# Norm gains loaded as single rows, tile squares ahead of the transposes, and a later first weight request, in a hybrid attention layer

## The edit

The two gain arrays are no longer loaded as 128 x 2048. One row of each (8 KB) is loaded first of all; TensorE multiplies a column of ones (one partition) with it in fp32, 512 columns at a time, into the four `pmo` banks, and VectorE copies each bank into the repeated array (`spread`). The slots at the beginning go from N0 N1 T0 N2 N3 T1 T2 T3 to N0 N1 N2 N3 T0 T1 T2 T3. Tiles 2 and 3 are transposed into `pmo` banks, and the second half of tile 3 is evicted by ScalarE. The first half of the first weight group is requested once tile 2 has landed (before: at once), the second half once tile 3 has, as before. Convolution steps 16 to 21 move from the evictions of the last `a` group to behind the transposes of tiles 10 and 11. In chunk 0 of the second part the eight squares for chunk 1 move from the V slots into the K slots of heads 3 to 6, and the sum and root of chunk 1 from head 4 to head 7.

```diff
--- before.py
+++ after.py
@@ -1,4 +1,6 @@
 from contextlib import ExitStack
+
+import itertools
 
 import numpy as np
 import ml_dtypes
@@ -119,7 +121,7 @@
                 out.append(("FN", j - 1))
         elif slot[0] == "V":
             _, i, cg, part = slot
-            if part == 7 and cg in (0, 2) and n + 1 < NCH:
+            if part == 7 and cg in (0, 2) and 1 <= n and n + 1 < NCH:
                 out.append(("SQ", 8 * (n + 1) + 2 * i + cg // 2))
             if n >= 3 and n % 2 == 1:
                 g = (n - 3) // 2
@@ -137,7 +139,9 @@
                 out.append(("Z",))
             if (h, part) == (3, 7):
                 out.append(("FA",))
-            if (h, part) == (4, 7) and n + 1 < NCH:
+            if n == 0 and 3 <= h <= 6 and part in (1, 5):
+                out.append(("SQ", 8 + 2 * (h - 3) + part // 5))
+            if (h, part) == ((4, 7) if n > 0 else (7, 3)) and n + 1 < NCH:
                 out.append(("RS", n + 1))
     while u < nt:
         out.append(("T", u))
@@ -283,6 +287,8 @@
             xb = [at(f"xb_{i}", [128, D], F32, A_WV + 8192 * i) for i in range(4)]
             g_rep = at("grep_1", [128, D], F32, A_X0 + 8192)
             mg_rep = at("mgrep_1", [128, D], F32, A_WK + 20480)
+
+            grow = [at("grow_1", [128, D], F32, A_XP), at("mgrow_1", [128, D], F32, A_V + 8256)]
             hb = [at(f"hb_{i}", [128, D], BF16, A_X1 + 4096 * i) for i in range(4)]
             acc = at("acc_1", [128, 4, 1024], F32, A_X1)
             ycT = at("ycT_1", [128, 4, 1024], BF16, A_X1)
@@ -315,6 +321,16 @@
             pSm = [ps(p2, f"pSm_{i}", [128, 512], F32) for i in range(2)]
 
             pTt = [pT, [pSm[i][:].bitcast(BF16).rearrange("p (a b) -> p a b", b=128) for i in range(2)]]
+
+            def tbank(t, half):
+
+                if t in (2, 3):
+                    return pmo[2 * (t - 2) + half][:].bitcast(BF16).rearrange("p (a b) -> p a b", b=128)
+                return pTt[t % 2][half]
+
+            def on_scalar(t, half):
+                return t % 2 == 0 or (t, half) == (3, 1)
+
             uflat = uext[:].rearrange("p c j t -> p (c j t)")
             d_xb = [sem(f"d_xb{i}") for i in range(4)]
             d_convw, d_wpw, d_grep, d_mg, d_ident = sem("d_convw"), sem("d_wpw"), sem("d_grep"), sem("d_mg"), sem("d_ident")
@@ -327,6 +343,7 @@
             s_omm, s_oevA, s_oevV = sem("s_omm"), sem("s_oevA"), sem("s_oevV")
             s_cv, s_lsq, s_ls, s_lv, s_lrt = sem("s_cv"), sem("s_lsq"), sem("s_ls"), sem("s_lv"), sem("s_lrt")
             s_u2, s_mvone = sem("s_u2"), sem("s_mvone")
+            s_gbm, s_gbe = sem("s_gbm"), sem("s_gbe")
             s_ms, s_mex, s_mpv, s_mrec, s_ym = sem("s_ms"), sem("s_mex"), sem("s_mpv"), sem("s_mrec"), sem("s_ym")
 
             NTL = 12
@@ -348,7 +365,9 @@
 
             def tr_evac(t, half):
 
-                return (s_trA if t % 2 == 0 else s_trV), (t // 2) * 2 + half + 1
+                act = on_scalar(t, half)
+                n = sum(on_scalar(*v) == act for v in itertools.product(range(NTL), range(2)) if v <= (t, half))
+                return (s_trA if act else s_trV), n
 
 
             groups = WGROUPS
@@ -375,7 +394,7 @@
                         for qc in range(3 if kind in "ab" else 2):
                             put(kind, wi, ct, qc)
 
-            oslots += [("N", 0), ("N", 1), ("T", 0), ("N", 2), ("N", 3), ("T", 1), ("T", 2), ("T", 3), ("N", 4), ("N", 5)]
+            oslots += [("N", 0), ("N", 1), ("N", 2), ("N", 3), ("T", 0), ("T", 1), ("T", 2), ("T", 3), ("N", 4), ("N", 5)]
 
 
 
@@ -414,7 +433,7 @@
                     if t == 1:
                         oslots.append(("FV", fv))
                         fv += 1
-            oslots += [("T", 10), ("T", 11), ("CV", 22, 110)]
+            oslots += [("T", 10), ("T", 11), ("CV", 16, 110)]
             for wi in range(4, 16):
                 kind = groups[wi][0]
                 n0 = len(oslots)
@@ -530,12 +549,11 @@
                     if t >= 4:
                         e.wait_ge(s_h, t - 3)
                     if t == 0:
+                        e.dma_start(out=grow[0][0:1, :], in_=g_rep_d[0:1, :]).then_inc(d_grep, 16)
+                        e.dma_start(out=grow[1][0:1, :], in_=mg_rep_d[0:1, :]).then_inc(d_mg, 16)
+                    if t == 1:
                         e.dma_start(out=ident[:], in_=ident_d).then_inc(d_ident, 16)
                     e.dma_start(out=xb[t % 4][:], in_=tile_src(t)).then_inc(d_xb[t % 4], 16)
-                    if t == 0:
-                        e.dma_start(out=g_rep[:], in_=g_rep_d).then_inc(d_grep, 16)
-                    if t == 7:
-                        e.dma_start(out=mg_rep[:], in_=mg_rep_d).then_inc(d_mg, 16)
                 e.dma_start(out=convw[:], in_=convw_d).then_inc(d_convw, 16)
                 e.dma_start(out=convp[:], in_=convp_d).then_inc(d_convw, 16)
                 e.dma_start(out=g_col[:], in_=g_col_d).then_inc(d_gcol, 16)
@@ -565,6 +583,7 @@
                 def load_x0(a):
                     e.dma_start(out=xT[0][:, a:a + 8, :], in_=xT_d[0, :, a:a + 8, :]).then_inc(d_xT[0], 16)
 
+                e.wait_ge(d_xb[2], 16)
                 load_half(0, 0)
                 e.wait_ge(d_xb[3], 16)
                 load_half(0, 1)
@@ -584,6 +603,13 @@
                     load(wi)
 
             def p2_tensor(e):
+                e.wait_ge(s_cst, 1)
+                for b in range(2):
+                    e.wait_ge((d_grep, d_mg)[b], 16)
+                    for n in range(4):
+                        if b == 1:
+                            e.wait_ge(s_gbe, n + 1)
+                        e.matmul(out=pmo[n][:], lhsT=ones_f[0:1, :], rhs=grow[b][0:1, n * 512:(n + 1) * 512], start=True, stop=True).then_inc(s_gbm, 1)
                 for slot in oslots:
                     if slot[0] == "T":
                         t = slot[1]
@@ -591,11 +617,13 @@
                             e.wait_ge(d_ident, 16)
                         e.wait_ge(s_h, t + 1)
                         for half in range(2):
-                            if t > 1:
-                                e.wait_ge(*tr_evac(t - 2, half))
+                            if t in (2, 3):
+                                e.wait_ge(s_gbe, 8)
+                            elif t > 3:
+                                e.wait_ge(*tr_evac(t - 4 if t < 6 else t - 2, half))
                             for kk in range(8):
                                 k = half * 8 + kk
-                                inst = e.transpose(out=pTt[t % 2][half][:, kk, :], in_=hb[t % 4][:, k * 128:(k + 1) * 128], identity=ident[:])
+                                inst = e.transpose(out=tbank(t, half)[:, kk, :], in_=hb[t % 4][:, k * 128:(k + 1) * 128], identity=ident[:])
                             inst.then_inc(s_tr, 1)
                     elif slot[0] == "MS":
                         a = slot[1]
@@ -639,9 +667,11 @@
                                 e.wait_ge(d_w[t], 16 * wfill[wi])
                         if mi >= 4:
                             e.wait_ge(*ev_of[mi - 4])
+                        elif mi == 0:
+                            e.wait_ge(s_gbe, 8)
                         if kind == "b" and qc < 2:
                             e.wait_ge(*tr_evac(4 * qc + 2, 1))
-                            e.wait_ge(*tr_evac(4 * qc + 3, 1))
+                            e.wait_ge(*tr_evac(4 * qc + 3, 0))
                         if kind == "b" and qc == 2:
                             e.wait_ge(*tr_evac(8, 1))
                             e.wait_ge(*tr_evac(9, 1))
@@ -668,6 +698,8 @@
                                                 start=(ci == 0), stop=(ci == 3))
                         else:
                             for k in range(16):
+                                if kind == "b" and qc < 2 and k == 8:
+                                    e.wait_ge(*tr_evac(4 * qc + 3, 1))
                                 if kind in MOVING and first_use and k == 8:
                                     e.wait_ge(d_w[1], 16 * wfill[wi])
                                 if kind in ("fg", "mg"):
@@ -697,10 +729,10 @@
                         e.activation(out=s_[:, 1:2], in_=s_[:, 0:1], func=AF.Sqrt, bias=cst[:, 0:1], scale=1.0 / D).then_inc(s_rt, 1)
                     elif slot[0] == "T":
                         t = slot[1]
-                        if t % 2 == 0:
-                            for half in range(2):
+                        for half in range(2):
+                            if on_scalar(t, half):
                                 e.wait_ge(s_tr, 2 * t + half + 1)
-                                e.copy(out=tile_dst(t, half), in_=pTt[0][half][:]).then_inc(s_trA, 1)
+                                e.copy(out=tile_dst(t, half), in_=tbank(t, half)[:]).then_inc(s_trA, 1)
                     elif slot[0] == "MS":
                         a = slot[1]
                         for mt in range(2):
@@ -793,7 +825,12 @@
                 e.memset(cst[:, 0:1], EPS).then_inc(s_cst, 1)
```

(22 more changed lines are left out.)

## The program it belongs to

```python
h = rmsnorm(x, norm_g)                     # x: (8192, 2048) f32
proj = h @ w_in                            # w_in: (2048, 6664)
(cv_a, cv_b, cv_gate, fq, fk, fv, f_logit, fox_gate, mq, mem_gate) = split(proj)

u = cv_a * sigmoid(cv_b)                   # conv group, 512 channels
u = causal_depthwise_conv(u, conv_w, conv_b)          # 31 taps
u = silu(layernorm(u, conv_ln_g, conv_ln_b))
y_conv = (u @ w_conv_pw) * silu(cv_gate)

logf = log_sigmoid(f_logit + b_f)          # forgetting attention, 8 heads of 128
y_fox = fox_attention(fq, fk, fv, logf) * silu(fox_gate)      # causal, 128-query blocks

mk, mv = split(rmsnorm(mem, mem_norm_g) @ w_mem_kv)   # 256 memory tokens, 4 heads
y_mem = memory_attention(mq, mk, mv) * silu(mem_gate)

x = x + concatenate([y_conv, y_fox, y_mem]) @ w_out
return rmsnorm(x, final_g)
```

## Baseline

| | |
|---|---|
| median of 3 runs | 1644.82 us (1643.03 to 1646.23) |
| the profiled execution, by the same clock | 1647.14 us |
| its span, slowest core (core 4) | 1645.6 us |
| spans of the 8 cores | 1636.0 to 1645.6 us |
| granted TensorE clock of the cores | 0.996 to 0.999 |
| TensorE busy (PE) | 1581.6 us, 96% of the span |
| VectorE busy (DVE) | 755.3 us, 46% |
| ScalarE busy (ACT) | 933.7 us, 57% |
| DMA | 192.97 MB, mean 117 GB/s |

### Profiler output for the unedited kernel

The page is one execution under the profiler, slowest core; times in us unless marked ns, Lnnn a source line. Parts: engine busy times, 40 slices in busy tenths (PEclk is TensorE's granted clock), DMA queues, the critical chain, the costliest instruction groups (busy, mean ns, idle before and its releaser), DMA issues.

```text
span 1645.6 us, 32819 instructions; the slowest of 8 cores (1636.0 to 1645.6 us)
## 1 busy us (share of the span) xinstructions
PE 1581.6 (96%) x10829; PEld 963.8 (59%) x10968; DVE 755.3 (46%) x1818; ACT 933.7 (57%) x1861; POOL 65.0 (4%) x101
## 2 busy tenths in 40 slices
PE   3899999999999999999999999999999999999997
PEld 2465885455656565656565656566565665665443
DVE  4379996722334444334333433343343433343444
ACT  4633333551877777777676867665564654632432
POOL 1010100030000000000000000000000000001000
PEclk9999999999999999999999999999999999999999
DMA  9998985685505051506060615235162451739442
GB/s 246 243 177 185 199 181 93 125 231 127 139 24 129 27 120 42 128 28 135 27 142 14 159 24 133 47 116 116 40 157 42 118 116 49 143 60 205 174 141 90
DMA packets 51856, 192.97 MB, mean 117 GB/s; under 512 B 8048, under 2 KB 12784, under 8 KB 44144
## 3 DMA queue, kind: packets, MB, share of 16 engines
q0 software_dynamic: 13792, 65.54, 25.5%
q1 hardware_dynamic: 33312, 120.59, 23.4%
q10 hardware_dynamic: 4592, 4.72, 0.8%
HBM read 243.79 MB, written 12.58 MB: 156 GB/s over the span
## 4 chain that ended last, share of the span: by engine, by line
PE 83%; DMA 7%; issue 3%; DVE 3%; ACT 3%; another core or an unknown queue 0%; POOL 0%; DVEq 0%; ACTq 0%; SPq 0%; POOLq 0%
PE pm L1070 24%; PE pm L1056 22%; PE pO L1104 8%; PE pmm L680 8%; PE pS L1091 7%; PE pm L1122 6%; PE pmm L674 5%; DMA xp<-x_all 4%; DMA wv<-w_out 2%; DVE acc L809 1%; DMA xb<-x_own 1%; ACT xp L262 1%; ACT P L1188 1%; PE pmm L683 0%; PE pmm L678 0%
## 5 line engine op out<-in xcount | busy, mean ns | idle before, releaser
L1056 PE MATMUL pm<-wv,xT 128*128 128x384 bf16 (+1 forms) x3072 | 515.6, 310 | 0.3
L1070 PE MATMUL pm<-xT,wk 128*128 128x512 bf16 x1979 | 494.6, 379 | 3.7
L1185 ACT ACTIVATE P<-pS,bdg,rstd 128x128 bf16<-128x128 f32 x512 | 233.1, 456 | 289.5 <-PE pS L1091 191.6
L1056 PEld LDWEIGHTS pm<-wv,xT 128*128 128x128 bf16 x3072 | 285.6, 98 | 117.0
L1070 PEld LDWEIGHTS pm<-xT,wk 128*128 128x128 bf16 x2048 | 184.6, 98 | 148.4
L1188 ACT ACTIVATE P<-pS,bnd,rstd 128x384 bf16<-128x384 f32 (+2 forms) x448 | 264.2, 590 | 0.0
L1104 PEld LDWEIGHTS pO<-V,P 128*128 128x128 bf16 x2304 | 189.4, 98 | 121.7 <-issue 7.4
L1104 PE MATMUL pO<-V,P 128*128 128x129 bf16 x2304 | 256.9, 221 | 2.7 <-DVE P L1283 0.7
L1091 PE MATMUL pS<-qT,KT 128*128 128x384 bf16 (+3 forms) x732 | 236.6, 323 | 4.3 <-ACT P L1188 3.3
L1191 ACT ACTIVATE P<-pS,bnd,rstd 128x384 bf16<-128x384 f32 (+2 forms) x256 | 169.9, 671 | 91.0 <-PE pS L1091 77.6
L1222 DVE CAST KT<-pm 128x512 bf16<-128x512 f32 x128 | 88.4, 691 | 234.8 <-PE pm L1070 232.4
(11 more groups left out here) (141 smaller groups left out, 862.7 us busy)
## 6 DMA issues: line engine op xcount, KB each, us to landing
xp<-x_all SPq DMA_DIRECT2D x128, 512.0 KB, 4.9
xT<-x_t POOLq DMA_DIRECT2D x32, 1024.0 KB, 13.0
wb<-w_pack POOLq DMA_DIRECT2D x44, 512.0 KB, 15.6
xp<-w_in SPq DMA_DIRECT2D x32, 512.0 KB, 7.8
xb<-x_own SPq DMA_DIRECT2D x8, 1024.0 KB, 14.8
xo<-x_own SPq DMA_DIRECT2D x8, 1024.0 KB, 6.2
out<-obuf SPq DMA_DIRECT2D x15, 512.0 KB, 2.7
wv<-w_out POOLq DMA_DIRECT2D x8, 512.0 KB, 21.2
```

The costliest lines, as they stand in the source:

```text
L1056: inst = e.matmul(out=pm[gi % 2][:, 0:w], lhsT=x_[:, k, i * 128:(i + 1) * 128], rhs=wv[:, k, c0:c0 + w], start=(k == 0), stop=(k == 15))
L1070: inst = e.matmul(out=pm[gi % 2][:], lhsT=wk[:, k, h * 128:(h + 1) * 128], rhs=x_[:, k, :], start=(k == 0), stop=(k == 15))
L1185: inst = e.activation(out=P[t % NPB][:, 0:128], in_=pS[t % 2][:, 0:128], func=AF.Exp, bias=bdg[c % 2][:, kt, h:h + 1], scale=r_)
```

## Measured

Faster: a run takes 0.71% less time than it did.

| | before | after |
|---|---|---|
| median | 1644.56 us (5 runs) | 1633.2 us (5 runs) |
| ratio after / before, 95% interval | | 0.9929 (0.9914 to 0.9943) |
| the profiled execution | 1647.14 us | 1633.20 us |
| its slowest core | 1645.6 us (core 4) | 1631.7 us (core 1) |
| TensorE busy on that core | 1581.6 us | 1601.3 us |

The medians fell by 11.4 us. The two profiled executions lie 13.9 us apart, since that of before was 2.6 us above its median; stages read from the traces are to be compared with 13.9. Runs in which one die ran at a lower clock (two of the changed kernel's five, whose other three took 1632.24 to 1633.20 us) are left out of the ratios and of the times of the experiments.

What follows compares the result with a forecast made beforehand. The prediction saw the change acting on the first 130 us, before TensorE runs without gaps, and the seam at 390 us. Terms: 7 + 3.3 + 1.8 - 2 = 10 us, giving 1635 us, between 1629 and 1640.5.

Steps and rivals of the forecast that it cites:

- the beginning: Start of the kernel: projections start near 28 us instead of 35.2, a gain of 7 us.
- the convolution steps: Fourth group's evictions: six steps leave them, where TensorE waited 3.3 us for VectorE; counted as 3.3 us gained.
- the squares: Before the gate's logarithm: the squares leave its way, where TensorE waited 1.8 us; counted as 1.8 us gained.
- Bytes: Queues ahead of tile 3: 1.5 MB less of five and a half, at 291 GB/s worth 5.2 us.
- Tail: From tile 3 to the first projection: squares first and two more PSUM banks shorten 9.2 us by some 2 us.
- the spreading: At the beginning: the eight fp32 matmuls that spread the gains run while TensorE has nothing else.
- What lasts: Behind the first projection: second array's 1 MB, 4 us of saturated DMA, keeps weights and halo tiles in step; 7 us counted.
- The 2 us given back: Behind 128 us: VectorE, 93% busy, gets six steps more (8 us); LayerNorm sums or second chunk's scale may come late.
- The feared way to no gain: Before 300 us everything waits again for weights and VectorE's convolutions; late squares hold first attention ticks by 2 us: 1646 us.

## Review

### Why the prediction was right in the sum and off in several of its terms

The prediction said 1635 us (1629 to 1640.5) as 7 us at the beginning, 3.3 from the convolution steps, 1.8 from the squares, less 2 given back. The kernel takes 1633.2 us against 1644.56, ratio 0.9929 (0.9914 to 0.9943).

**The main cause.** The gain comes from three separate stretches in which TensorE stood, and only half a microsecond of it is lost later. Read as the median over the cores of TensorE's first start of each stage, it is 5.9 us at the first gate groups (117.9 to 112.0), another 5.0 at the second part (352.9 to 342.0), and another 3.6 at the first attention tick (413.1 to 398.6), 14.5 in all. At the output projection 14.0 us are left, which fits the 13.9 us between the two profiled executions; the medians of all runs are 11.4 us apart. Two parts carry most of it, about equally: with the six convolution steps alone put back into the evictions the kernel came to the second part 5.2 us later (ratio to before 0.9954, 0.9937 to 0.9971), with the whole gain arrays and the early weight request both put back 5.0 us later (ratio 0.9952, 0.9936 to 0.9968). Medians of equal stages scatter by up to 1.5 us from one profiled execution to another.

**The beginning: 5.9 us instead of 7, by other terms.** The prediction summed bytes ahead of tile 3 (5.2 us) and a shorter tail behind it, from tile 3 to the first projection (2 us).

- Bytes: this term was right, and a little small. As the median over the cores, ScalarE began to square tile 3 at 18.8 us instead of 25.6. With the arrays loaded whole and the weights requested at once, but the new slot order, it began at 24.8, so the bytes moved it by 6.0 us and the order by less than 1. The early weight half had also held back the gain array: with both in the way VectorE's first step waited for it until 15.12 us (16.65 before), with the array whole and the weights held back it came at 12.65 and waited for ScalarE. The Trainium skill says of this ("DMA: Bandwidth & Descriptors", section "Issuing engines are not separate DMA queues") that DMAs started by different engines run on the same 16 DMA engines and interleave. These runs agree: SyncE requested the array and GpSimd the weights, and holding back the weights brought the array earlier.
- Tail: this step failed. From the start of tile 3's squares to the first projection it took 8.9 us before and 9.0 after, as medians (9.2 and 10.4 on the slowest cores). The shortening itself came: with the arrays whole and the weights requested at once, the new order and banks alone gave 7.2 us. The change's other two parts took it back. The prediction said that the spreading ran while TensorE had nothing else, and left out VectorE: each 512-column copy out of PSUM costs 0.69 us, and the four of the second array stand as two pairs between the products of tiles 0, 1 and 2, so the product of tile 3 followed its squares by 4.1 us, where it was 2.8 with the arrays loaded whole. With the weights requested at once the tail was 8.0 us, so the copies cost 0.8. The remaining 1.0 is the later weight request, which the prediction counted only as bytes saved: on the slowest core the first half of the weights landed at 28.2 us and the first projection began at 28.64, and on every core it began 0.4 to 0.9 us behind that landing.
- What lasts: this step failed too. The later weight request gave 1.9 us at the first projection (30.2 without it, 28.3 with it), but 0.6 at the first gates; the slot order with its extra banks gave 2.0 and 0.3, and both 0.6 and 0.3 are within the scatter. The changed kernel's next two waits for weights (1.9 us on the slowest core) were 0.2 us or nothing on the slowest core with either put back: TensorE had only come earlier to weights and tiles under a DMA share of 1.02. The rows alone gave 2.0 at the first projection and 2.5 at the gates, and they take 2 MB away for good; together with the weight request, which only moves 0.5 MB, they gave 4.1. What is left of the 5.9 is 1.8 us. By difference, not by a run of its own, it belongs to the order and to whatever the moved convolution steps save ahead of the gates (0.5 us with them alone put back, within the scatter).

**The convolution steps: about 4 us instead of 3.3, and a wait beside them that the sum left out.** The mechanism was right, the term a little too small. The prediction took the idle time of TensorE's three waits for VectorE behind the evictions. But before the change TensorE began the fourth gate group 9.0 us after the first, where three groups without a wait need 5.3, so the starts lost 3.7 us; with the steps put back it was 9.5, so 4.2 us were lost where the waits sum to 3.8. The rest of the 5 us of this stretch is another wait. Before, TensorE stood for 0 to 3.0 us (median 1.65) until ScalarE had copied the memory keys, and ScalarE stood before a scaling of weights whose piece had not landed. On core 2 of the kernel before:

```profile
175.49 1.15 ACT L720 ACTIVATE wv<-xp,gcol 128x1024 bf16<-128x1024 f32 x1 [4.40 <-DMA xp<-w_in]
176.55 0.62 ACT L769 CAST mkT<-pmm 128x256 bf16<-128x256 f32 x2
...
177.04 14.13 PE L674 MATMUL pmm<-wb,hTo 128*128 128x256 bf16 x128 [2.99 <-ACT mkT L769]
```

In the changed kernel the median of this wait is 0 (0 to 1.7 us). Taking it, and one for the memory output on single cores, off each core's time from the first gates to the second part leaves 233.5 us before, 229.5 after and 233.9 with the steps alone put back. So the steps are worth 4 us and the shorter wait about 1. Which part of the change shortened that wait no run tells: in the kernels with something put back its median was 0 to 0.9. The six steps are 8 us of VectorE, and they did not come back as a wait: TensorE waited 0.8 us for the LayerNorm sum after, 0.9 before.

**The squares: 3.6 to 4 us instead of 1.8.** The mechanism was right: ScalarE's logarithm stood behind squares whose pieces had not landed. The term took the wait of one core, core 4, 1.8 us; over the eight cores it was 1.0 to 3.0 before and 0 after. It also left out what a wait can do to the clock: before, on six of the eight, the granted clock, as a mean from 345 to 420 us, was 0.98 instead of 1.00; on one of them the 88 matmuls behind the wait took 20.8 us instead of 19.2. From the first K projection to the first tick the cores took 29.9 to 33.6 us before (median 32.6) and 28.4 to 28.7 after. With the squares put back it was 30.8 us, and the time (ratio 0.9935) could not tell that kernel from the changed one, so about 2 of these 4 us are shown by a run and the rest by comparing before and after. Each return of the logarithm also pays a table load of 1.28 us on the slowest core. The Trainium skill ("ScalarE: Activation LUTs", section "What ACT_TABLE_LOAD costs") gives about 1283 ns for the load, and the trace agrees; it puts a drain of about 1380 ns beside it, which is not seen here: with the squares put back the load took from 380.04 to 381.32 us and the logarithm began at 381.66.

**The 2 us given back: nothing was.** The second chunk's scale was ready at 397.8 us on the slowest core, before its first tick at 400.2, and the way from the first tick to the output projection took 1102 us before and after. The feared way to no gain (everything waits again before 300 us) came only in small: the waits for weights. The DMA had 2 MB less to bring (243.79 to 241.70 MB from HBM); with the arrays loaded whole again TensorE waited 5.2 us for weights on the slowest core instead of 3.1.

The errors have different signs: the beginning was 1.1 us too high; the convolution steps 0.7, the memory keys' wait that the sum left out 1, the squares 1.8 and the give-back 2 too low. By the stages that makes 14.4 us instead of 10; the medians of the runs moved 11.4. The difference is mostly that the profiled execution of before, from which the stages are read, was 2.6 us above its median, and no run tells more of it. So it is in part luck that the forecast of 1635 us lies within 2 us of the measured time: the beginning came out too high and four terms too low, and 3 of the 4.4 us that remain do not show between the medians.

### What to carry to other kernels

Where several short stalls lie one behind another, read for each of them both the wait and the distance between the starts around it, since here the wait alone was too small (3.3 us against 3.7), and read all waits of the stretch on every core. Here the gain from bytes taken away lasted, while that from an order of requests or of slots, which only brought an engine earlier to a full DMA, was given back at the next wait for data. A request that is held back must be followed to its landing: here it took 11.9 us and became what the first projection waited for. When an array repeated over the partitions is built on the chip instead of loaded, count the copies out of PSUM on the engine that carries the chain. Those of an array that isn't needed yet could stand behind the chain; no run here tried it.

### What the runs showed of the hardware

A short stall of TensorE can cost more than its length. In the kernel before, core 0 waited 2.6 us for the logarithm, and its granted clock fell (windows: stretch, length, busy us by engine, granted clock, DMA share, GB/s):

```profile
380.00:390.00 10.00, 9.36 (x47) 4.29 (x44) 2.01 (x5) 3.56 (x7) 0.00 (x0) 1.00 0.86 209
390.00:400.00 10.00, 8.04 (x32) 3.59 (x33) 2.84 (x14) 1.93 (x4) 0.00 (x0) 0.83 0.31 103
400.00:410.00 10.00, 10.00 (x48) 4.53 (x47) 1.78 (x5) 0.50 (x2) 0.00 (x0) 1.00 0.00 0
```

The 88 matmuls behind the wait, in that kernel and in the changed one on the same core:

```profile
392.40 20.84 PE L1070 MATMUL pm<-xT,wk 128*128 128x512 bf16 x88
```

```profile
379.96 19.16 PE L1110 MATMUL pm<-xT,wk 128*128 128x512 bf16 x88
```

That is 1.7 us on top of a wait of 2.6. A mean of 0.83 over 10 us of a clock that has two levels, 1.2 and 2.4 GHz, is a third of the stretch at the lower one. The length of the wait does not decide it alone: with the squares put back core 2 waited 2.7 us, and its granted clock stayed at 1.00:

```profile
370.00:380.00 10.00, 9.34 (x46) 4.32 (x45) 2.00 (x4) 3.42 (x6) 0.00 (x0) 1.00 0.82 224
380.00:390.00 10.00, 7.83 (x38) 3.90 (x40) 2.99 (x14) 2.07 (x5) 0.00 (x0) 1.00 0.23 81
```

The fp32 product of one row with a column of ones is no small thing either: 512 columns are two matmul instructions, and the copies behind them came 1.7 us apart, so the two arrays kept TensorE busy from 2.90 us until the first transposes at 16.82 us. The product of tile 0 was there at about 15.2 us; that delay cost nothing here, since the product of tile 3 came only at 23.01 us and the first weights at 28.2.
